# A two-layer diffusion backbone: expert results named by expert number, the lower one read early, and the work behind them split in halves

### What does this kernel compute?

```python
def _moe(h, router_w, router_b, w_gate, w_up, w_down):
    scores = jax.nn.sigmoid((h @ router_w).astype(jnp.float32))
    ...
    _, idx = lax.top_k(jnp.where(in_group, sel, -jnp.inf), TOP_K)
    wts = jnp.take_along_axis(scores, idx, axis=-1)
    wts = wts / jnp.sum(wts, axis=-1, keepdims=True)
    gates = jnp.sum(jax.nn.one_hot(idx, N_EXPERTS, dtype=jnp.float32) * wts[..., None], axis=1)
    out = jnp.zeros_like(h)
    for e in range(N_EXPERTS):
        a = jax.nn.silu(h @ w_gate[e]) * (h @ w_up[e])
        out = out + gates[:, e:e + 1] * (a @ w_down[e])
    return out
...
    cx = cx + m_ctx[5] * y[:bsz * n_ctx]          # layer 0 only
    lat = lat + m_lat[5] * y[bsz * n_ctx:]
```

### Which lines change?

The two results of a token are now told apart by the number of their experts and not by which was the first choice: two more VectorE operations make of `oh` the lower and the higher one. The lower result never comes from expert 15, so its loads wait only for experts 0 to 14; the higher one still waits for `end`. Every higher tile has a semaphore of its own. `keep_busy` behind the experts goes from 28 to 16 (layer 0) and from 26 to 10 (layer 1). VectorE adds and mixes the first half of the tokens before it adds the second. Behind layer 0, ScalarE squares and TensorE takes the mean product for the 256 context tokens first, then for the 256 latent ones, in place of 512 at a time; TensorE does so after all its transposes.

```diff
             def load_results(l):
 
                 m = moes[l]
+                by_token = Ys[0:2 * TL[l] * P, :].rearrange("(t p k) d -> t k p d", p=P, k=2)
+                sp.wait_ge(m.y_out[0], 16 * len(m.y_c) * (E // 2))
+                sp.wait_ge(m.y_out[1], 16 * len(m.y_c) * (E // 2 - 1))
+                for t in range(TL[l]):
+                    sp.dma_start(Wt[:, t, :], by_token[t, 0]).then_inc(m.low_in, 16)
                 sp.wait_ge(m.end, l + 1)
-                for s in m.y_out:
-                    sp.wait_ge(s, 16 * len(m.y_c) * (E // 2))
-                by_token = Ys[0:2 * TL[l] * P, :].rearrange("(t p k) d -> t k p d", p=P, k=2)
+                sp.wait_ge(m.y_out[1], 16 * len(m.y_c) * (E // 2))
                 for t in range(TL[l]):
-                    for k, to in enumerate((Wt, Ht)):
-                        sp.dma_start(to[:, t, :], by_token[t, k]).then_inc(m.y_in[t // 2], 16)
+                    sp.dma_start(Ht[:, t, :], by_token[t, 1]).then_inc(m.high_in[t], 16)
...
-                keep_busy((28, 26)[l])
+                keep_busy((16, 10)[l])
...
-            norm("mix1", Vt, 0, 2)
+            for k in range(KC):
+                pe.wait_ge(ctx_sq, k + 1)
+                pe.matmul(ps[:, 2, 0:CTX], mean, Vt[:, k, 0:CTX], start=(k == 0), stop=(k == KC - 1))
+            norm("mix1", Vt, CTX, 2)
...
+                act.wait_ge(m.low_in, 16 * sum(TL[0:l + 1]))
                 for t in range(T):
-                    act.wait_ge(m.y_in[t // 2], 64)
                     act.mul(Wt[:, t, :], Wt[:, t, :], wk[:, 0, t:t + 1]).then_inc(m.w1_r, 1)
...
-            squares(0, lambda k: (moes[0].mix_x, KC + k + 1))
+            for k in range(KC):
+                act.wait_ge(moes[0].mix_x, k + 1)
+                act.activation(Vt[:, k, 0:CTX], X[:, k, 0:CTX], ACT.Square).then_inc(ctx_sq, 1)
+            squares(CTX, lambda k: (moes[0].mix_x, KC + k + 1))
...
+                v.wait_ge(m.pair_r, l + 1)
+                link(v.tensor_tensor(oh[:, 1, 0:T, :], pair[:, 0, 0:T, :], pair[:, 1, 0:T, :], ALU.mult))
+                link(v.tensor_tensor(oh[:, 0, 0:T, :], pair[:, 0, 0:T, :], oh[:, 1, 0:T, :], ALU.subtract))
...
-                for t in range(T):
-                    v.wait_ge(m.y_in[t // 2], 64)
-                    v.wait_ge(m.w1_r, t + 1)
-                    v.scalar_tensor_tensor(Wt[:, t, :], Ht[:, t, :], wk[:, 1, t:t + 1], Wt[:, t, :],
-                                           ALU.mult, ALU.add).then_inc(m.mix_r, 1)
-                for g in range(KC * T // 2):
-                    st, k = g // KC + t0 // 2, g % KC
+                for half in range(T // 2):
+                    st = half + t0 // 2
                     cs = slice(st * CTX, (st + 1) * CTX)
-                    v.wait_ge(m.mix_t, g + 1)
-                    v.scalar_tensor_tensor(X[:, k, cs], ps[:, 4 + g % 4, 0:CTX], mod[l][:, 5 * KC + k, st:st + 1],
-                                           X[:, k, cs], ALU.mult, ALU.add).then_inc(m.mix_x, 1)
+                    for t in range(2 * half, 2 * half + 2):
+                        v.wait_ge(m.high_in[t], 16 * (l + 1 if t < TL[1] else 1))
+                        v.wait_ge(m.w1_r, t + 1)
+                        v.scalar_tensor_tensor(Wt[:, t, :], Ht[:, t, :], wk[:, 1, t:t + 1], Wt[:, t, :],
+                                               ALU.mult, ALU.add).then_inc(m.mix_r, 1)
+                    for k in range(KC):
+                        g = half * KC + k
+                        v.wait_ge(m.mix_t, g + 1)
+                        v.scalar_tensor_tensor(X[:, k, cs], ps[:, 4 + g % 4, 0:CTX], mod[l][:, 5 * KC + k, st:st + 1],
+                                               X[:, k, cs], ALU.mult, ALU.add).then_inc(m.mix_x, 1)
```

More of the change, by code:

```diff
@@ L335, in build @@
         n_sq, n_ms, n_hr, n_h = sem("n_sq"), sem("n_ms"), sem("n_hr"), sem("n_h")
+        ctx_sq = sem("ctx_sq")
         NORM = {k: i for i, k in enumerate(("mix0", "ffn0", "mix1", "ffn1", "fin"))}
@@ L340, in chunk_done @@
             eng.wait_ge(s, NORM[name] * KC + k + 1)
-        once = {k: sem(f"moe_{k}") for k in ("end", "route_p", "route_c", "route_t", "score_r", "pair_r", "rank_p", "slot_r", "over_r", "num_r", "idx_r", "wrow_r", "hs_w", "rec_w")}
+        once = {k: sem(f"moe_{k}") for k in ("end", "route_p", "route_c", "route_t", "score_r", "pair_r", "rank_p", "slot_r", "over_r", "num_r", "idx_r", "wrow_r", "hs_w", "rec_w", "low_in", *(f"high_in{t}" for t in range(NT)))}
         class Moe:
@@ L364, in __init__ @@
                     s(k) for k in ("o_step", "o_ids", "o_in", "o_w", "o_out"))
-                self.y_in = [s("y_in0"), s("y_in1")][0:l and 1 or 2]
+                self.low_in, self.high_in = once["low_in"], [once[f"high_in{t}"] for t in range(NT)]
                 self.w1_r = s("w1_r")
@@ L889, in experts @@
                     if k == 0:
-                        pe.wait_ge(m.mix_r, 2 * (g // KC) + 2)
+                        pe.wait_ge(m.mix_r, 2 * (g // KC + 1))
                     if g >= 4:
@@ L1469, in experts @@
                 v.tensor_tensor(pair[:, 0, 0:T, :], oh[:, 0, 0:T, :], oh[:, 1, 0:T, :], ALU.add).then_inc(m.pair_r, 1)
-                def by_choice(at, n):
-                    return cst[:, at:at + n * T].rearrange("p (k t) -> p k t", k=n).unsqueeze(3).to_broadcast([P, n, T, E])
+                v.wait_ge(m.pair_r, l + 1)
+                link(v.tensor_tensor(oh[:, 1, 0:T, :], pair[:, 0, 0:T, :], pair[:, 1, 0:T, :], ALU.mult))
+                link(v.tensor_tensor(oh[:, 0, 0:T, :], pair[:, 0, 0:T, :], oh[:, 1, 0:T, :], ALU.subtract))
                 def chosen(l, kind):
```

### What does the profiler show before the change?

How to read it: one execution, slowest core, us unless ns; L and a number is a source line. 1 busy time by engine, 2 the same in 40 slices (tenths; PEclk the granted TensorE clock), 3 DMA queues, 4 the chain that set the end, 5 groups by cost and what they waited for, 6 DMA issues and landing times.

```text
span 1166.3 us, 12320 instructions
## 1 busy us (share of the span) xinstructions
PE 1042.5 (89%) x4740; PEld 507.2 (43%) x4740; DVE 367.1 (31%) x808; ACT 279.5 (24%) x490; POOL 195.3 (17%) x178
## 2 busy tenths in 40 slices
PE   5699998999999989779779999999898997888778
PEld 3244433443644433233366446444585433333327
DVE  2279996113512111011132104327325211111013
ACT  3346564217010110000024002214522100000003
POOL 2058881000312212111200000000002111111010
PEclk9799999999799999889979999999898999998997
DMA  9952169428699999999583224108438999999932
GB/s 321 385 208 104 41 219 328 173 82 332 249 395 389 390 420 398 384 411 397 197 319 116 72 74 143 40 33 279 154 119 324 401 404 399 404 414 410 420 127 109
DMA packets 64662, 308.62 MB, mean 265 GB/s; under 512 B 6424, under 2 KB 6773, under 8 KB 52306
## 3 DMA queue, kind: packets, MB, share of 16 engines
q1 hardware_dynamic: 56192, 290.47, 64.2%
q0 software_dynamic: 6896, 12.86, 3.3%
q10 hardware_dynamic: 1506, 4.36, 1.0%
HBM read 301.31 MB, written 14.73 MB: 271 GB/s over the span
## 4 chain that ended last, share of the span: by engine, by line
PE 61%; DMA 22%; DVE 9%; ACT 3%; SPq 2%; issue 2%; PEldq 0%; DVEq 0%; POOL 0%; POOLq 0%; ACTq 0%
DMA ring<-in_moe_w_up 16%; PE ps L783 15%; PE ps L799 7%; PE ps L1006 7%; DVE ps L1707 6%; PE ps L671 5%; PE ps L973 5%; PE ps L1002 5%; PE ps L935 4%; DMA H<-in_moe_w_up 3%; PE ps L1071 2%; PE ps L689 2%; SPq L489 2%; DMA ring<-in_ada_w 2%; PE ps L1043 2%
## 5 line engine op out<-in xcount | busy, mean ns | idle before, releaser
L783 PE MATMUL ps<-ring,UB 128*64 128x512 f32 (+1 forms) x1024 | 254.0, 555 | 30.4 <-DMA ring<-in_moe_w_up 18.0
L783 PEld LDWEIGHTS ps<-ring,UB 128*64 128x64 f32 (+1 forms) x1024 | 86.2, 135 | 145.8 <-issue 137.1
L588 POOL DMA_INDIRECT UB<-token_rows,idx x32 | 31.3, 978 | 674.5 <-DVE idx L1505 425.9
L1585 DVE COPY UB<-ps 128x384 f32<-128x384 f32 (+1 forms) x32 | 15.7, 491 | 375.8 <-PE ps L671 375.8
L935 PE MATMUL ps<-H,ring 128*128 128x512 f32 x256 | 112.2, 601 | 1.8 <-ACT H L1158 1.8
L580 POOL TENSOR_TENSOR V<-V,zrow 128x512 f32<-128x512 f32 x77 | 98.0, 1273 | 74.4 <-ACT zrow L1250 64.2
L1190 ACT ACTIVATE sg<-ps 64x512 f32<-64x512 f32 (+1 forms) x46 | 24.1, 525 | 345.4 <-PE ps L783 345.3
L1707 DVE SCALAR_TENSOR_TENSOR ps<-UB,cw,ps 128x512 f32<-128x512 f32 x146 | 99.8, 751 | 1.1
L1006 PE MATMUL ps<-H,ring 128*128 128x256 f32 (+1 forms) x256 | 87.4, 491 | 3.8 <-ACT H L1158 2.8
L799 PE MATMUL ps<-ring,UB 128*64 128x512 f32 (+1 forms) x432 | 82.3, 550 | 2.0 <-issue 2.0
L935 PEld LDWEIGHTS ps<-H,ring 128*128 128x128 f32 x256 | 49.2, 193 | 64.2 <-issue 62.9
(11 more groups left out here) (231 smaller groups left out, 1169.7 us busy)
## 6 DMA issues: line engine op xcount, KB each, us to landing
ring<-in_moe_w_gate SPq DMA_DIRECT2D x22, 2048.0 KB, 31.4
ring<-in_moe_w_up SPq DMA_DIRECT2D x22, 2048.0 KB, 31.4
ring<-in_ada_w SPq DMA_DIRECT2D x21, 2048.0 KB, 11.7
ring<-in_moe_w_down SPq DMA_DIRECT2D x21, 2048.0 KB, 28.3
ring<-in_conv_pw_w SPq DMA_DIRECT2D x6, 2048.0 KB, 18.9
ring<-in_diff_w_qkv SPq DMA_DIRECT2D x6, 2048.0 KB, 20.0
V<-in_moe_w_up SPq DMA_DIRECT2D x4, 2048.0 KB, 28.6
H<-in_moe_w_down SPq DMA_DIRECT2D x4, 2048.0 KB, 29.3
```

What stands on the lines that cost most here:

```text
L783: mm = pe.matmul(dst, hT[l][b][:, k * M:(k + 1) * M][:, half_rows(h)], w[:, k, c * n:(c + 1) * n], start=(k == 0), stop=(k == KC - 1))
```

### What were the times without the change?

| what | value |
|---|---|
| three timed runs | 1162.47, 1165.93, 1167.18 us (median 1165.93) |
| the profiled execution, its own time | 1167.94 us |
| its span | 1166.3 us |
| TensorE busy | 1042.5 us, 89% of the span |
| the chain that ended last | PE 61%, DMA 22%, DVE 9% |
| mean granted TensorE clock | 0.947 |
| last expert but one scattered, layer 0 | GpSimd issues at 573.72 and 575.01 us |
| last expert scattered, layer 0 | GpSimd issues at 580.89 and 582.18 us |
| last expert scattered, layer 1 | GpSimd issues at 1135.11 us |
| a scatter from issue to landing, around the end of layer 1 | 2.5 us (median) |
| result loads issued | from 585.25 us (layer 0, 8 of 512 KB) and from 1138.12 us (layer 1, 4 of 512 KB) |
| a load of results from issue to landing, layer 1 | 5.1 us into `Wt`, 5.8 us into `Ht` (median) |

### What did the forecast say?

The prediction took the serial stretch behind each layer's experts to be bound by latency. Gains of 5.8 us (layer 1) and 6.4 us (layer 0), less 0.6 us for routing, made 11.6 us: 1154.3 us, between 1149.5 and 1159.5 us.

### What happened to the run time?

The edit saved 0.58% of the run time.

The changed kernel takes 1160.05 us (median of 14 runs, 1156.46 to 1163.95), the kernel before 1166.95 us in the same series (1161.65 to 1169.82). The ratio is 0.9942, with a 95% interval of 0.9929 to 0.9954: faster by 6.8 us, between 5.4 and 8.3. The forecast was 1154.3 us (1149.5 to 1159.5), a gain of 11.6 us, and the measured time lies outside that range. Of the 5.75 us between forecast and measurement, 4.8 us are missing gain; the other 1.0 us comes from the kernel before, which took 1166.95 us in this series and 1165.93 us in the runs that the forecast started from.

A forecast was written before the change was run, and what follows sets the result against it.

The forecast's parts named there:

- the forecast 6.4: Behind layer 0's experts: mean product ends near 610 us against 617.48, 7.4 us less about 1, leaving 6.4 us gained.
- the allowance in layer 0: Layer 0: about 1 us taken off the 7.4 us for a later end signal and lower clock after TensorE's pause.
- the strongest way to a slower kernel: Less filler halves TensorE's clock, early loads delay last scatters, ending at 1171 us; slower by over 0.5%: chance 0.02.
- The filler in layer 0: Behind layer 0's experts: sixteen filler matmuls end near 594 us, by when the first half is summed.
- Layer 1: Behind layer 1's experts: sum ready near 1145.4 us, transposes 6.3 us earlier, less 0.5, leaving 5.8 us gained.
- my allowance of 0.5: Layer 1: 0.5 us taken off for the last scatter sharing the DMA engines with the lower loads.
- Routing: In each routing: two new VectorE operations cost about 0.2 us apiece, 0.6 us in sum on the path.
- Whether the gain carries to the end: Behind layer 0: TensorE-bound attention and expert weights starting with slots it frees carry layer 0's 6.4 us through.

The follow-up runs named there:

- layer 0's part alone: Changed kernel with both results behind layer 1's experts read behind the end signal again, 26 filler matmuls there; ratio to the kernel before 1.0003 (0.9985 to 1.0022).
- layer 1's part alone: Changed kernel with layer 0's early reads, 16 filler matmuls and work by halves undone (28 filler matmuls again); ratio to the kernel before 0.9969 (0.9949 to 0.9990).

### Why was the prediction wrong?

The change reads the lower of a token's two expert results while expert 15 is still being worked on, cuts the filler matmuls behind the experts and orders the work by halves. I forecast a gain of 11.6 us, 5.8 in layer 1, 6.4 in layer 0, less 0.6 for routing. Measured were 6.8 us (5.4 to 8.3). The side was right, the size was not. The loss is in layer 0: from the issue of its last scatter to the moment at which ScalarE can take the logarithm of the next norm's mean square, the traces give 35.3 us before and 34.0 after, 1.4 us for the forecast 6.4.

**The main cause.** In layer 0 the 2 MB of early loads held up the last scatter of expert results, and with it the signal that everything else waits for. From issue to landing the scatter took 6.14 us where it had taken 2.27, and the signal came 7.1 us behind the issue instead of 3.1. With those loads put behind the scatter the signal was back at 3.1 us, but then all 4 MB were read behind it, and the mean square was ready only 0.7 us sooner. With half of them left early, issued equally long ahead of the scatter (3.9 us), the scatter took 2.32 us, the signal was at 3.2, and the mean square was ready 28.9 us behind the scatter's issue instead of 34.0: 3.5 us of that by the earlier signal, 1.5 by a clock that came back sooner. The times agree with this without proving it: with layer 0's part alone the kernel ran at 1.0003 of the time before (0.9985 to 1.0022), no gain; with half of the early loads alone at 0.9928 (0.9904 to 0.9951), which does not stand clear of the changed kernel's 0.9942 (0.9929 to 0.9954); with half of the early loads and 10 filler matmuls in layer 0 for 16 at 0.9897 (0.9874 to 0.9921), which does, and is the size of gain that had been forecast for the change as it was.

**The step that failed** was the allowance in layer 0. I took off "about 1 us for a later end signal and a lower clock after TensorE's pause". The signal alone was 4.0 us late and the clock took another 2.3: 6.3 us for a term of 1, which accounts to 0.3 for the 5 us that layer 0 lacks. I had seen that the loads and the last scatter share the DMA engines and charged 0.5 us for it in layer 1, but set no price of its own for layer 0, where twice the bytes are moved and both of the last scatters are issued into them. Both were set from no row, though the trace of the kernel before has rows of such a meeting. The 28 scatters of layer 0 between 340 and 570 us, issued while SyncE loads expert weights, took 9.6 and 10.1 us from issue to landing (medians, the last column):

```profile
expert_rows<-zrow,wrow POOLq DMA_INDIRECT x14, 9.6
expert_rows<-UB,wrow POOLq DMA_INDIRECT x14, 10.1
```

The last four, with no such loads beside them, took 2.7 us. I used only the fast value, that of a scatter with nothing beside it. The loads of that stage are larger than the early ones, and gathers of token rows run on GpSimd's own queue there, so these rows are not the price of this case. But they show scatters 7 us slower beside loads, where I allowed 1 us in one layer and 0.5 in the other.

**The clock.** I had named the clock, together with delayed scatters, as the strongest way to a slower kernel. No slower kernel came of it, and of the two the clock was the smaller cost. TensorE stood still for 3.5 us between the transposes of the two halves and worked at a granted clock of 0.50 behind that: 3.68 us for the transposes, 4.90 us for the context mean product. With eight filler matmuls put into the gap they took 2.63 and 3.62, and 2.3 us came back in the trace. The length of the pause alone does not set the price: behind the same 3.5 us with half of the early loads the two took 3.37 and 3.62 us, and behind 4.8 us with ten filler matmuls 3.30 and 3.62. The Trainium skill, in "TensorE: Matmul & The Clock Gate", section "Part 1: The HAM clock gate", says that the slow state is the default and activity releases it. This case's trace agrees: 0.50 behind the pause, from 605.3 to 611 us, and 1.00 from 612 us on.

**The filler in layer 0.** Forecast: 16 filler matmuls end at 594 us, just as the sum is there. Their length was near the forecast (9.1 us for some 8.7), but their start moved with the signal to 590.3 and they ended at 599.4, 1.6 us after the sum at 597.9. Counting filler from the signal makes each microsecond of a late signal cost a full one, however early the data is in. With the signal back in time and 16 filler matmuls the sum waited 2.6 us for them; with ten it did not wait.

**Layer 1** came out near its forecast in the traces. Expected were 5.8 us. From the last scatter to the end the traces give 6.2 us (24.75 us in the mean of six executions with this part, 30.94 in two without). By time, layer 1's part alone gained 3.6 us (1.2 to 5.9), so the traces' value is not confirmed by it. With 1 MB of early loads the scatter took 3.35 us for 2.37, and the signal came 1.0 us late, twice my allowance of 0.5. The transposes still started 5.6 us earlier, as the two high tiles were in 4.3 and 5.6 us behind the signal. The last mean product took 3.91 us for 5.31 before, but that is the clock of one execution and no effect of the change: with layer 1's part undone it took 3.91 too, and with layer 0's lower loads put behind the scatter, where layer 1 is the changed one, 5.74.

**Routing.** I charged 0.6 us for the two new VectorE operations in each layer. They cost nothing on the path: from the first rank matmul to VectorE's first comparison of ranks the stretch is 1.63 us in both traces of layer 1, and in layer 0 it is 13.5 us in both from the last transposes of the rows to the list of row numbers. They run while TensorE counts the ranks. So this term, which nothing showed, hid 0.6 us of what was missing elsewhere.

**Whether the gain carries to the end**: I said that it would, as the attention behind layer 0 is bound by TensorE. The traces bear it out. For the first 165 us behind the logarithm the steps on the critical chain stand at the same distance from it in all eight traces, to 0.02 us. From there to the norm ahead of layer 1's experts the clock makes up to 2 us of difference (see the last section), and from that norm to the last scatter of layer 1 the traces before and after take 262.4 and 262.3 us. But the two kernels that read two of layer 0's lower tiles early, whose logarithm comes soonest, take 255.3 us from it to that norm where the changed kernel takes 253.5, so in their traces 1.8 us of the gain is gone again there. The kernel before takes 255.2, so nothing ties this to the change.

### What carries over to other kernels?

A load that is pulled forward to overlap with the last write of a stage can delay that write, and if a signal hangs on the write, the delay is paid by all that follows. Pull forward only what will be in by the time at which the write would land by itself. Here 1 MB, issued 3.9 us ahead of the write, was in 1.5 us behind its issue, and the write took 2.3 us as if alone; 2 MB, issued 3.8 us ahead, were in 6.0 us behind it, and the write took 6.1. Look for a stage of the same kernel in which such a write already runs beside loads: its rows show how much is at stake. Filler work that starts at a signal must be sized from the signal to the data, and sized anew when either moves. When work is split in halves, look at what the engine with a falling clock does between them.

### What did the runs show of the hardware?

- An indirect write of GpSimd's queue, 2.3 us alone, takes 6.0 to 6.3 us (three traces) with 2 MB of SyncE's loads under way, though the two are on different queues (q0 and q1 of the page) and the DMA engines moved only 245 to 270 GB/s in that time, against 390 to 393 from 602 to 609 us. In the changed kernel it landed at 589.38 us, 0.14 us after ScalarE, which waits for all four early loads, had started (589.24). So it is in all nine stretches of the traces where a scatter met early loads that were still under way (three in layer 0, six in layer 1): it landed 0.1 to 0.5 us after the last of them. It does not wait for every load issued ahead of it, though: beside the expert weights of layer 0, whose loads take some 20 to 40 us to land, scatters land in about 10. The Trainium skill, in "DMA: Bandwidth & Descriptors", section "Queues, rings and completion order", says that a DMA engine serves its queues in turn, packet by packet, and also that a completion is written only after all earlier writes of that engine, across its queues. The second statement would let a small write finish with the large loads around it, as seen here; no run here fully separates it from a plain sharing of the engines, so the mechanism stays open.
- The clock falls at different places in different executions, even in code that is the same in all of them. At the end of the attention, which the change does not touch, the last eight matmuls of the value product took 3.78 us in the trace before and 3.07 after, the eight ahead of them 2.59 and 1.99, and the four transposes between them 1.12 and 0.66. These differences add up to the 1.8 us by which the stretch from layer 0's logarithm to the norm ahead of layer 1's experts is shorter in the trace after (253.5 us for 255.2). In the experiments the last eight took 1.99 to 3.78 us, and 3.78 in all three traces with the longest stretch (255.2 to 255.3 us; the other five take 253.2 to 253.9).
- The last store can drain unevenly. In the profiled execution after, the span ended 6.2 us after the first output store was issued, with some 20 to 30 GB/s moving for the last 1.8 us of traffic; in the other seven executions it ended 4.3 us after. That 1.9 us is in the span of 1159.1 us and in no other trace, with or without the change.
